# Attention with values as the stationary side in two column tiles, outputs by feature scaled with spread reciprocals, and three key chunks in the edge blocks

## The edit

The operands of `weigh` change sides: the values (64 columns) are stationary and the transposed probabilities (128 columns) move, so that head 0 writes output partitions 0 to 63 and head 1 partitions 64 to 127. The sum comes out by feature. `outputs` goes; `spread` multiplies the reciprocals, broadcast over 64 columns, with the identity, in two column tiles as well, ScalarE copies that to SBUF (`copy_r`), and `normalise` multiplies with it. Blocks 1 and 8 leave out the key chunk that lies outside the sequence, so that they have three chunks instead of four; their scores, maxima, exponentials, transposes, copies and weighing get shorter.

```diff
+        def chunks_of(i):
+            return 1 if i == 0 else 3 if i in (1, BLOCKS - 1) else 4
+        def window_of(i):
+            first = max(i - 1, 1)
+            last = min(i + 1, BLOCKS - 1)
+            masked = [(n - first, j) for j, n in enumerate((i - 1, i + 1)) if first <= n <= last]
+            return first, last - first + 1, masked
...
-                    pe.matmul(outs[h][:, 0:TW], q_blk[par][heads[h], c, :], keys[heads[h], i * P - P:i * P - P + TW],
+                    pe.matmul(outs[h][:, 0:own * P], q_blk[par][heads[h], c, :],
+                              even[heads[h], 12, first * P:(first + own) * P],
                               start=True, stop=False, skip_group_check=True)
...
-                    for j in range(2):
+                    for n, (at, j) in enumerate(masked):
...
-                    for k in range(1 if prompt else 4):
+                    for k in range(chunks_of(i)):
                         mm = pe.transpose(psum[:, 4 + h, k * P:(k + 1) * P], prob[:, h, k * P:(k + 1) * P],
...
-                for h in range(2):
-                    out = psum[:, 6, c * P + HD * h:c * P + HD * h + HD]
-                    for k in range(nk):
...
-                        mm = pe.matmul(out, prob_t[c % 2][:, h, k * P:(k + 1) * P], v, start=k == 0,
-                                       stop=k == nk - 1)
+                for k in range(nk):
+                    block = 0 if prompt else NT if k == nk - 1 else window_of(i)[0] + k
+                    for h in range(2):
+                        mm = pe.matmul(psum[HD * h:HD * h + HD, 6, c * P:(c + 1) * P],
+                                       vt[:, block, HD * h:HD * h + HD], prob_t[c % 2][:, h, k * P:(k + 1) * P],
+                                       start=k == 0, stop=k == nk - 1)
...
-            def outputs(i):
-                pe.wait_ge(o_ready, i + 1)
-                wait(pe, y_low, i)
+            def spread(i):
+                pe.wait_ge(rden_ready, i + 1)
+                wait(pe, o_ready, i)
                 for c in range(4):
-                    mm = pe.transpose(psum[:, 7, c * P:(c + 1) * P], o_sb[:, c * P:(c + 1) * P], s.ident[:])
-                mm.then_inc(y_full, 1)
+                    for h in range(2):
+                        one = rden[:, 2 * c + h:2 * c + h + 1].to_broadcast([P, HD])
+                        mm = pe.matmul(psum[HD * h:HD * h + HD, 7, c * P:(c + 1) * P], one, s.ident[:],
+                                       start=True, stop=True)
+                mm.then_inc(r_full, 1)
...
-                    if c == 2 and prev is not None:
-                        outputs(prev)
+                        if c == 1:
+                            spread(prev)
...
+            def copy_r(i):
+                act.wait_ge(r_full, i + 1)
+                wait(act, o_ready, i)
+                act.activation(r_sb[:], psum[:, 7, :], ACT.Copy).then_inc(r_ready, 1)
...
                         copy_t(i, c - 1, prompt)
+                        if c == 1 and prev is not None:
+                            copy_r(prev)
...
             def normalise(i):
-                dve.wait_ge(rden_ready, i + 1)
+                dve.wait_ge(r_ready, i + 1)
                 dve.wait_ge(pv_done, 4 * i + 4)
...
+                dve.tensor_tensor(o_sb[:], psum[:, 6, :], r_sb[:], ALU.mult).then_inc(o_ready, 1)
```

More of the change, by code:

```diff
@@ L1280, in attention_stage @@
     top, negm, rows, es, den, rden = (sb(n, [P, HEADS]) for n in ("top", "negm", "rows", "es", "den", "rden"))
+    r_sb = sb("inverse_by_feature", [P, 512])
     scale = HD ** -0.5
@@ L1288, in attention_stage @@
                              "pt_act", "pt_dve"))
-        pv_done, es_ready, den_ready, rden_ready, o_ready, y_full, y_high, y_low, nsink_ready = (
-            sem(n) for n in ("pv_done", "es_ready", "den_ready", "rden_ready", "o_ready", "y_full", "y_high",
-                             "y_low", "nsink_ready"))
+        pv_done, es_ready, den_ready, rden_ready, o_ready, r_full, y_high, r_ready, nsink_ready = (
+            sem(n) for n in ("pv_done", "es_ready", "den_ready", "rden_ready", "o_ready", "r_full", "y_high",
+                             "r_ready", "nsink_ready"))
         x_back = sem("x_back")
@@ L1339, in scores @@
                     return
-                keys = even[:, 12:14, :].rearrange("p a t -> p (a t)")
+                first, own, masked = window_of(i)
+                ctx_at = slice(own * P, (own + 1) * P)
                 for h in range(2):
-                    pe.matmul(outs[h][:, 0:TW], q_blk[par][heads[h], c, :], keys[heads[h], i * P - P:i * P - P + TW],
+                    pe.matmul(outs[h][:, 0:own * P], q_blk[par][heads[h], c, :],
+                              even[heads[h], 12, first * P:(first + own) * P],
                               start=True, stop=False, skip_group_check=True)
                 for h in range(2):
-                    pe.matmul(outs[h][:, TW:512], q_blk[par][heads[h], c, :], ctx_k[heads[h], :],
+                    pe.matmul(outs[h][:, ctx_at], q_blk[par][heads[h], c, :], ctx_k[heads[h], :],
                               start=False, stop=False, skip_group_check=True)
                 for h in range(2):
-                    for j in range(2):
-                        mm = pe.matmul(outs[h][:, 2 * j * P:(2 * j + 1) * P], ident_bf[:], window[:, i - 1, j, :],
-                                       start=False, stop=j == 1, skip_group_check=True)
+                    for n, (at, j) in enumerate(masked):
+                        mm = pe.matmul(outs[h][:, at * P:(at + 1) * P], ident_bf[:], window[:, i - 1, j, :],
+                                       start=False, stop=n == len(masked) - 1, skip_group_check=True)
                 mm.then_inc(s_full, 1)
@@ L1363, in weigh @@
             def weigh(i, c, prompt):
-                nk = 1 if prompt else 4
+                nk = chunks_of(i)
                 pe.wait_ge(pt_act, 4 * i + (c + 1))
@@ L1406, in finish @@
                 weigh(i, 3, prompt)
-                outputs(i)
+                spread(i)
             blocks(pe, run, finish)
@@ L1421, in exps @@
             def exps(i, c, prompt):
-                wide = P if prompt else 512
+                wide = P * chunks_of(i)
                 act.wait_ge(negm_ready, 4 * i + (c + 1))
@@ L1437, in copy_t @@
                 act.activation(prob_t[c % 2][:, 0, 0:wide], psum[:, 4, 0:wide], ACT.Copy).then_inc(pt_act, 1)
+            def copy_r(i):
+                act.wait_ge(r_full, i + 1)
+                wait(act, o_ready, i)
+                act.activation(r_sb[:], psum[:, 7, :], ACT.Copy).then_inc(r_ready, 1)
             def high(i):
-                act.wait_ge(y_full, i + 1)
-                act.activation(s.hh[:, 4:8, ds(i * P, P)], psum[:, 7, :].rearrange("p (c w) -> p c w", w=P),
+                act.wait_ge(o_ready, i + 1)
+                act.activation(s.hh[:, 4:8, ds(i * P, P)], o_sb[:].rearrange("p (c w) -> p c w", w=P),
                                ACT.Copy).then_inc(y_high, 1)
@@ L1457, in finish @@
                 copy_t(i, 3, prompt)
+                copy_r(i)
                 high(i)
@@ L1494, in denominators @@
                 dve.wait_ge(den_ready, i + 1)
-                wait(dve, o_ready, i)
+                wait(dve, r_full, i)
                 dve.reciprocal(rden[:], den[:]).then_inc(rden_ready, 1)
             def copy_t(i, c, prompt):
-                wide = P if prompt else 512
+                wide = P * chunks_of(i)
                 dve.wait_ge(pt_full, 4 * i + (c + 1))
@@ L1504, in normalise @@
             def normalise(i):
-                dve.wait_ge(rden_ready, i + 1)
+                dve.wait_ge(r_ready, i + 1)
                 dve.wait_ge(pv_done, 4 * i + 4)
[L1507 to L1511, removed]
+                wait(dve, y_high, i)
+                dve.tensor_tensor(o_sb[:], psum[:, 6, :], r_sb[:], ALU.mult).then_inc(o_ready, 1)
             def low(i):
@@ L1515, in low @@
                 dve.wait_ge(y_high, i + 1)
-                dve.tensor_tensor(s.hl[:, 4:8, cols], psum[:, 7, :].rearrange("p (c w) -> p c w", w=P),
-                                  s.hh[:, 4:8, cols].bitcast(F32), ALU.subtract).then_inc(y_low, 1)
+                dve.tensor_tensor(s.hl[:, 4:8, cols], o_sb[:].rearrange("p (c w) -> p c w", w=P),
+                                  s.hh[:, 4:8, cols].bitcast(F32), ALU.subtract)
             def run(i, par, prev, prompt):
```

## The computation

```python
def block(args):                       # one block of 128 latent tokens; 8 heads of 64 features, 2 key heads
    k_n = lax.dynamic_slice_in_dim(kp, start, 3 * ATT_BLOCK, axis=1)   # the block, the one before, the one behind
    v_n = lax.dynamic_slice_in_dim(vp, start, 3 * ATT_BLOCK, axis=1)
    valid = in_window & ((kpos >= 0) & (kpos < T))[None, :]
    s_w = jnp.where(valid, einsum('bikgd,bjkd->bkgij', q_n, k_n) * scale, NEG)
    s_c = einsum('bikgd,bckd->bkgic', q_n, ctx_k) * scale              # 128 context keys
    m = maximum(maximum(max(s_w), max(s_c)), sk)
    p_w, p_c = exp(s_w - m), exp(s_c - m)
    den = sum(p_w) + sum(p_c) + exp(sk - m)                            # sk: the head's sink
    return (p_w / den) @ v_n + (p_c / den) @ ctx_v
```

## Where the time went without the edit

| what | value |
|---|---|
| time, median of 3 runs | 3666.24 us (3665.84 to 3668.38) |
| span of the profiled execution | 3662.2 us |
| PE busy over the whole span | 3312.6 us (90%) |
| DVE busy / ACT busy over the whole span | 1859.9 us (51%) / 1052.1 us (29%) |
| the attention stage in the trace | about 395 to 563 us |
| L1378 (`weigh`) matmuls in it | x528, 67.5 us, mean 284 ns |
| L1359 (`turn`) matmuls in it | x264, 36.9 us, mean 282 ns |
| L1386 (`outputs`) matmuls in it | x36, 6.5 us, mean 309 ns |
| L1477 (`largest`) reductions over 1,024 elements | x32, mean 1223 ns |
| L1427 (`exps`) over 512 elements | x64, mean 683 ns |
| L1437 (`copy_t`, ACT) over 512 elements | x32, mean 596 ns |
| L55 matmuls, 128 rows, 384 moving columns, one at a time | x3624, mean 342 ns |

### One profiled run, no edit

The page is one execution under the profiler, slowest core; times in us unless marked ns, Lnnn a source line. Parts: engine busy times, 40 slices in busy tenths (PEclk is TensorE's granted clock), DMA queues, the critical chain, the costliest instruction groups (busy, mean ns, idle before and its releaser), DMA issues. The chain is left out here.

```text
span 3662.2 us, 52205 instructions
## 1 busy us (share of the span) xinstructions
PE 3312.6 (90%) x20358; PEld 3160.4 (86%) x20358; DVE 1859.9 (51%) x2724; ACT 1052.1 (29%) x1630; POOL 1217.3 (33%) x1025
## 2 busy tenths in 40 slices
PE   3985699899999999869999999999898999999996
PEld 2982489799999999769899899889797999999995
DVE  8757553653344433746765765676644222232226
ACT  3226441311111111154453544445413111111110
POOL 2214101321111212146656656665623112112111
PEclk7997799999999999989999999999999999999998
DMA  4520101121121111222213232232220111111111
GB/s 169 189 103 9 60 2 41 64 92 65 67 84 64 64 64 66 101 44 76 68 50 60 74 66 43 75 76 48 82 95 32 41 41 47 41 41 41 41 47 69
DMA packets 103603, 238.13 MB, mean 65 GB/s; under 512 B 8109, under 2 KB 61133, under 8 KB 100429
## 3 DMA queue, kind: packets, MB, share of 16 engines
q1 hardware_dynamic: 103372, 234.82, 20.6%
HBM read 217.54 MB, written 17.26 MB: 64 GB/s over the span
## 5 line engine op out<-in xcount | busy, mean ns | idle before, releaser
L55 PE MATMUL psum<-h_high,panel_high 128*128 128x384 f32 x3624 | 1240.6, 342 | 83.7 <-DVE h_low L533 62.0
L56 PE MATMUL psum<-h_low,panel_high 128*128 128x384 f32 x3624 | 1220.0, 337 | 1.5 <-issue 1.5
L57 PE MATMUL psum<-h_high,panel_low 128*128 128x384 f32 x3624 | 1219.3, 336 | 0.0
L187 POOL TENSOR_TENSOR panel_low<-panel_raw,panel_high 128x1024 fp32r<-128x1024 f32 x165 | 409.6, 2483 | 1720.1 <-ACT panel_high L182 1675.9
L55 PEld LDWEIGHTS psum<-h_high,panel_high 128*128 128x128 f32 x3624 | 686.7, 189 | 127.0 <-issue 98.9
L56 PEld LDWEIGHTS psum<-h_low,panel_high 128*128 128x128 f32 x3624 | 687.2, 190 | 2.9 <-issue 2.7
L57 PEld LDWEIGHTS psum<-h_high,panel_low 128*128 128x128 f32 x3624 | 686.3, 189 | 0.0
L885 DVE TENSOR_TENSOR ffn_product<-ffn_silu_gate,psum 128x1152 f32<-128x1152 f32 x44 | 59.6, 1354 | 712.0 <-PE psum L57 710.7
L182 ACT ACTIVATE panel_high<-panel_raw 128x1024 fp32r<-128x1024 f32 x195 | 205.1, 1052 | 666.2 <-PE psum L57 560.3
L55 PE MATMUL psum<-ffn_mid_high,panel_high 128*128 128x384 f32 x1056 | 355.8, 337 | 17.9 <-DVE ffn_product L885 10.4
L57 PE MATMUL psum<-ffn_mid_high,panel_low 128*128 128x384 f32 x1056 | 354.4, 336 | 0.0
(11 more groups left out here) (347 smaller groups left out, 4772.7 us busy)
## 6 DMA issues: line engine op xcount, KB each, us to landing
panel_raw<-in_stream SPq DMA_DIRECT2D x197, 512.0 KB, 3.3
ffn_mod_panels<-in_wmod SPq DMA_DIRECT2D x24, 1024.0 KB, 8.0
dn_rep<-blocks_spill SPq DMA_DIRECT2D x16, 1152.0 KB, 7.6
in_mod_panels<-in_wmod SPq DMA_DIRECT2D x16, 1024.0 KB, 5.9
dn_qg<-rows_spill SPq DMA_DIRECT2D x16, 576.0 KB, 15.3
first_mod_panels<-in_wmod SPq DMA_DIRECT2D x8, 1024.0 KB, 14.0
x<-in_x SPq DMA_DIRECT2D x3, 1536.0 KB, 14.3
x<-in_x SPq DMA_DIRECT2D x1, 4608.0 KB, 15.1
```

The costliest lines, as they stand in the source:

```text
L55: pe.matmul(out, wh, xh, start=first, stop=False)
L56: pe.matmul(out, wh, xl, start=False, stop=False)
L57: return pe.matmul(out, wl, xh, start=False, stop=last)
L187: pool.tensor_tensor(self.wl[buf][:], self.raw[buf][:], self.wh[buf][:].bitcast(F32), ALU.subtract).then_inc(self.split_low.sem, 1)
```

## Expected

TensorE sets the pace before the change; afterwards a loop through VectorE and ScalarE does. Gains of 11 us (six inner blocks), 9 (two edge blocks) and perhaps 1 (tail) make 21 us: 3645 us, between 3636 and 3655.

## Measured

The edit saved 0.58% of the run time.

The changed kernel takes 3640.27 us, median of 5 runs (3637.38 to 3643.96), against 3665.84 us of the kernel before in the same comparison (5 runs, 3652.70 to 3668.38). The ratio is 0.9942 with a 95% interval of 0.9926 to 0.9957, so it is faster by 0.43 to 0.74%, about 21 us by the ratio (the two medians lie 25.6 us apart). The forecast was 3645 us, between 3636 and 3655.

What follows compares the result with a forecast made beforehand.

Steps and rivals of the forecast that it cites:

- The weighing halves, and the spread costs as much: Latent blocks: overlapping column tiles cut a weighing from 1.90 to about 0.95 us; the new spread takes as much.
- three column tiles of another stage: Sign of overlap at L283: twelve matmuls of 384 columns in 2.73 us, 0.23 us each.
- The 342 ns: Time of one 384-column matmul alone, set against 0.23 us each at L283 as a sign that column tiles overlap.
- the loop through VectorE and ScalarE sets the pace: Latent blocks: 3.6 us from maxima to copy's end, then transposes, weighing, scores; about 6.7 us per two steps, 3.35 a step.
- An inner block comes to 14.7 us, 1.8 less: Inner latent blocks, with spread, its copy and VectorE's wait: about 14.7 us, 1.8 less; six give 11 us.
- Nine microseconds for the two edge blocks, one for the tail: Edge blocks: loop links shorter by a quarter or so, about 12 us each, 9 less for two; tail perhaps 1.
- The ways to the other side: Two cases against the gain: TensorE's clock halves, or tiles run in turn; slower had 0.04, within 0.2% 0.08.
- the pessimistic case: Gaps on TensorE halve its clock: 13.2 us of work a block takes 26, whole near 3733 us; slower had 0.04.
- The case that tiles one after the other would leave no gain: Without tile overlap, edge blocks' gain and spread's cost about cancel: no change; within 0.2% had 0.08.

## Looking back

### Why the prediction was right in its sum and wrong in its terms

The main cause of the gain, by the largest share, is that the two heads' matmuls of a weighing run at once in two column tiles: 16 instructions in 1.09 us instead of 1.90. With the same operands, but all of one tile's matmuls ahead of the other's, they took 1.58 us, an inner block took 16.96 us, as before the change, and the stage gave back 6.9 of its 18.1 us. Another 4.2 us are TensorE's clock, which fell in the stage's tail before and not after, and 3.3 us are the third key chunk in the edge blocks. Of the 3.7 us that are left, 2.3 lie in the tail, and 1.3 in the prompt block, whose time scatters by 1.0 us with the wait for a DMA.

**The weighing halves, and the spread costs as much.** The forecast took 0.95 us for each, from three column tiles of another stage that overlap. The matmuls lasted 1.09 and 1.04 us and started 0.92 to 1.03 us ahead of what follows. This step was right, on a comparison that was not of like with like. That other stage's twelve matmuls, 0.23 us each, ran at a granted clock of 0.54. The 342 ns set beside them are the mean duration of instructions of 384 columns that overlap in one tile: at half clock these start 0.32 us apart, at full clock 0.17. Like with like, the rows showed a factor of 1.4 for three tiles, less than the two that was taken. The Trainium skill, page "TensorEngine Tiling (Array Packing)", section "When to Use Tiling", names this exchange of sides with two column tiles for a moving side of 64 columns, and the page's section "Theoretical Speedup" gives up to 2 for a dimension of at most 64. The trace has 1.90 to 1.09, a factor of 1.7.

**Then the loop through VectorE and ScalarE sets the pace.** Right in kind: with TensorE's work unchanged, taking the writing of the high and low parts out of that loop shortened a block from 15.9 to 15.5 us. In the changed kernel the transposes at 450.49 us wait for ScalarE's copy out of PSUM, which ended at 450.38. The same page's section "PSUM Bottleneck" says that tiling speeds up TensorE but not the copies out of PSUM, which may become the bottleneck after a fourfold speedup; this trace shows such a wait at a factor of 1.7.

**An inner block comes to 14.7 us, 1.8 less.** This is the term that was mis-sized. A block of four chunks took 15.9 us, and before the change 17.0 rather than the 16.5 of the one pair of starts that was read. The stretch of six blocks gave 7.2 us and not 11, and some 0.7 of that is the third chunk in the first steps of block 8. The forecast walked the loop twice a block, with 3.6 us from the maxima to ScalarE's copy and 3.06 on TensorE each time, and added some 1.3 for the spread and its waits. The trace has two chains, steps 0 and 2 and steps 1 and 3, and the spread on TensorE and the low part and the denominators on VectorE all stand in the first. From the end of the scores to the start of their transposes that chain takes mostly 4.31 us in step 0 and 3.72 in step 2: the low part and the denominators on VectorE, which the forecast put at nothing, make the difference of 0.6; 0.4 of it went when the low part was moved. On TensorE a round takes 3.49 us, and 4.36 with the spread: the forecast's links were read where its matmuls followed each other without a gap (scores 1.24 us), but the next engine waits for the end of the last one (scores 1.47 us). Together 4.31, 4.36, 3.72 and 3.49 are 15.9.

**Nine microseconds for the two edge blocks, one for the tail.** The nine come to 4.5 for each block: 1.8 as in the inner ones, and 2.7 for the third chunk. The third chunk was sized about right for the two: 3.3 us of the stage as measured, and about 5 with block 1 at full clock. The place was wrong. Block 1 gained 0.9 us where 4.5 were forecast, since TensorE's clock fell to half for 6 us behind a gap of 2.7 us; with that gap filled by idle transposes the block was 1.9 us shorter. And even at full clock the tiles gained nothing in block 1: with four chunks it took 24.1 us, as before the change. The tail, which holds most of block 8, gained 8.7 us where 5.5 were forecast for both: the kernel before had lost its clock there behind a gap of 1.7 us, and with that gap filled its tail fell from 22.2 to 18.0 us. So 4.2 us of the gain are a fall of the clock that did not happen again. The forecast had seen that fall in the trace and did not count its return.

That the sum came out is in good part luck: 3.8 us too much for the inner blocks and 3.6 for block 1 stand against 3.2 too little for the tail and 1.3 in the prompt block. 21 us were forecast, 18.1 came in the stage, and about 21 in the total, whose rest scatters by more than the difference.

**The ways to the other side.** The clock did fall behind a gap, as the pessimistic case said, but for 6 us and not for the stage. The case that tiles one after the other would leave no gain was not met as it stands. With one tile's matmuls issued ahead of the other's the tiles still overlapped in part (1.58 us, where no overlap would take about 1.9 by an estimate from the spacing of the matmuls). That kernel took 0.9957 of the time before (0.9941 to 0.9974): its six inner blocks kept 1.2 of their 7.2 us, its tail 8.5 of 8.7.

### What to carry to other kernels

When an engine stops being the limit, write the loop that takes over as separate chains, one per buffer parity, put each once-per-block piece into the chain in which it stands, and take the longest. Read each link to the end of the last matmul, since that end releases the next engine, and look at the order in which the other engines take their work: half of the spread moved to the slack chain made a block 0.2 us longer than without that move, as the maxima then waited behind the scaling on VectorE. The order of neighbouring matmuls decides how much two column tiles overlap: alternate the tiles. At the ends of a stage, look up the granted clock on both sides of every gap of TensorE before a gain or loss there is put down to the work.

### What the runs showed of the hardware

The length of a gap alone did not tell whether the clock fell. Behind gaps of TensorE of 1.7 us (tail of the kernel before), 2.3 us (block 1 of the kernel with the spread in two halves) and 2.7 us (block 1 of the changed kernel) it fell from 2.4 to 1.2 GHz. Behind gaps of 1.6 us (tail of the changed kernel), 1.8 us (its tail with four chunks in the edge blocks) and 2.4 us (block 1 of that kernel) it stayed at 2.4 GHz. What told them apart is open.

Two column tiles overlap even when one tile's matmuls are all issued ahead of the other's: the second tile's first matmul started with three of the first tile's eight still to start. With the tiles alternating, a weighing took 1.09 us; with one tile first, 1.58. Within one tile, matmuls with 64 stationary and 128 moving columns started 0.11 us apart, as did those with 128 stationary and 64 moving columns in the kernel before, so the exchange of sides pays here by the overlap.
